# Low parts written over the raw weights: eight slots, half-chunk loads of 512 KB, splits five half chunks ahead

## The chip, the cores and the metric

The kernel runs on one core of a Trainium2 chip. The metric is the time of the device in microseconds (us). TensorE multiplies matrices, VectorE (DVE in the rows), ScalarE (ACT) and GpSimd (POOL) do the rest of the arithmetic, SyncE (SP) issues nearly all loads.

## The reference

Two transformer-like blocks follow each other, in float32, on 256 tokens of 2048 channels. Of their many steps only the matrix products matter here:

- first block: `rmsnorm(x) @ w_in` (q, k, v, gates and convolution inputs), a chunkwise mLSTM over four heads, a gated convolution, two branch products, `merged @ w_out`; then `rmsnorm(h) @ w_up` (2 x 5504 columns), a causal convolution over the tokens with `silu(gate) * val`, and `@ w_down`; a norm at the end;
- second block, with 16 meta tokens put before the 256: `rmsnorm(h) @ w_in` in five parts (a pooling mixer, a recurrent unit with its gates, a gelu part, two gate parts), `merged @ w_out`, and `relu(rmsnorm(h) @ mlp_w1)**2 @ mlp_w2` with 8192 columns, then the last norm.

All weights, some 500 MB, are read once. The products are wanted to float32 accuracy.

## The kernel before

**How a product is computed.** TensorE runs in a reduced float32 format, here `fp32r`. So each operand is split in a high part, rounded to that format, and a low part, the rest: `w = whi + wlo`, `x = xhi + xlo`. A product is three matmuls: `whi*xhi + whi*xlo + wlo*xhi` (lines 552, 553 and 554; 579 to 581 where the 16 meta tokens are in). The tokens are the moving columns (256, or 272), the weights are loaded into the array.

**How the weights come in.** A *group* is 512 output columns (four tiles of 128); a *chunk* is 512 rows of the weights for them, 1 MB; a *half* is half a chunk, 256 rows, and gives 2 x 4 x 3 = 24 matmuls. There are 952 halves in all, numbered through the whole program; "half e" is the last one of a group. A group of a product over 2048 rows has 8 halves. The halves of the phase `up_3` (448 to 463) have three tiles and not four, so 18 matmuls; `down_2` (464 to 487) has 11 row tiles, so six halves a group, the last with one row tile and 12 matmuls. The halves of `pool_in` begin at 488.

SP loads a chunk into one of four buffers of `raw` (`load`, line 411). ScalarE copies a half of it, rounded, into one of four slots of `whi` (`split` of ScalarE, line 869). VectorE subtracts: `wlo = raw - whi` (`split` of VectorE, line 1294). TensorE uses both slots.

**What waits for what.** `chunk_loaded` says that a load has landed; `hi_ready`, `lo_ready` and `half_used` count splits and the halves that TensorE is done with. ScalarE's split of half n waits for its load and for TensorE to be done with half n - 4; VectorE's waits for ScalarE's. A load of chunk c waits for `lo_ready`, that is until the splits of chunk c - 4 are made.

**What sets the order.** Each engine runs its own list, written by one loop that is alike for ScalarE and VectorE (`stream`; `stream_one` where a phase has one group). While TensorE works at half k of a group, the lists have first the split of the half AHEAD = 3 further on, and then step k + 1 of the work on the group before (`follow`): step 0, right after a group's last split, takes the sums out of PSUM on VectorE (lines 1307, 1586), the others are biases, convolutions, gates and the splits of the next operands. In the phases up_x a chain runs over steps 0 to 5: line 1307 on VectorE, biases on ScalarE (1065), the convolution (1619), products (1629, 1633), the high part on ScalarE (1073) and the low part on VectorE (1317). TensorE needs its result in the next phase, for the last quarter of the rows. In `down_2` the work on a group is 1586 on VectorE, 898, 901 and 890 on ScalarE, and 1322 and 1332 on VectorE. So a split stands in one queue with the group work, and each can hold up the other.

In the start the tokens come in four quarters: TensorE turns them (501), VectorE copies them (1345), ScalarE and VectorE make the high and low parts (890, 1332). Behind the second quarter the splits of halves 0 to 3 are done; half 4 comes after the fourth. VectorE's token sum (1364) follows the fourth quarter, and TensorE needs it after half 4 (627). Later in the start a chain of short steps of the mLSTM gates (VectorE 1448 to 1458, with ScalarE between) ends in TensorE's line 702, after half 13, and another in line 750, after half 43.

Of the kernel before, what the change touches and what calls it, by code (L numbers as in the profile page):

```python
# [4 lines left out]
F32 = mybir.dt.float32  # L5
# [6 lines left out]
P = 128  # L12
# [7 lines left out]
CK = 4  # L20
NC = GW * P
HALF = CK // 2 * NC
RAW = 4
SLOTS = 4
AHEAD = 3
HEADS, DQK, DV = 4, 128, 256
GATE_COL = 3072
FF_TILES = 43
# [20 lines left out]
def plan():  # L49
    names = [  # L50
        ("qkvo", 6, 4), ("conv_in", 6, 4), ("mix_gate", 8, 4),
        ("branch_m", 4, 2), ("branch_c", 4, 2), ("out1", 4, 4),
        ("up_0", 8, 4), ("down_0", 4, 4), ("up_1", 8, 4), ("down_1", 4, 4),
        ("up_2", 4, 4), ("up_3", 2, 4), ("down_2", 4, 3),
        ("pool_in", 4, 4), ("lru_in", 4, 4),
    ]
    names += [(name, 0 if name.startswith("gates") else 1, 1 if name[:5] in ("gates", "mix_p") else 4)
              for name in MIXED]
    names += [("lru_gate", 4, 4), ("out2", 4, 4)]
    for q in range(4):  # L60
        names += [(f"mlp1_{q}", 4, 4), (f"mlp2_{q}", 4, 4)]
    unrolled = ("down_2", "lru_in", "pool_in", "up_3")
    phases, g, c = {}, 0, 0
    for name, groups, chunks in names:
        ph = Phase(name, groups, chunks, name in unrolled)
        ph.g0, ph.c0 = g, c
        g += groups
        if name in MIXED:

            ph.index = int(name[-1])  # L70
            ph.s = ph.g0 % 2 if groups else 0
            ph.g0 -= ph.s
            ph.c0 -= ph.s * chunks
            ph.first = 2 * ph.c0
            c += chunks
        else:
            c += int(groups * chunks)
            assert g % 2 == 0 and c % RAW == 0
        phases[name] = ph
    return phases, g, c  # L80

# [18 lines left out]
def build(nc, a, out):  # L100
    PH, GROUPS, CHUNKS = plan()
    ctx = ExitStack()
    with ctx:
# [8 lines left out]
            return sems[name]  # L112


        raw = sb("raw", [P, RAW, CK * NC])
        whi = sb("whi", [P, SLOTS, HALF], F32R)
        wlo = sb("wlo", [P, SLOTS, HALF], F32R)
        h = sb("h", [P, NT, T])

# [97 lines left out]
        mask = work[:, 8336:8336 + T]  # L217
        onecol = sb("onecol", [P, HEADS, HEADS])

        chunk_loaded = [sem(f"chunk_loaded_{r}") for r in range(RAW)]  # L220
        hi_ready, lo_ready, half_used = sem("hi_ready"), sem("lo_ready"), sem("half_used")
        psum_freed = sem("psum_freed")


        STARTS_AT_FOUR = ("squared", "squares_summed")
        STARTS_AT_ONE = ("merged", "lru_out", "ff_split", "mlp_split")
        GATE_CHUNKS = [PH[f"gates_{q}"].c0 for q in range(4)]

# [62 lines left out]

            return int(4 * ph.chunks)

        def gates_loaded_by(c):

            return sum(1 for gate in GATE_CHUNKS if gate <= c and gate % RAW == c % RAW)

        def chunk_value(ph, i, loc):  # L300


            if isinstance(i, int):
                c = (2 * ph.c0 + HB(ph) * i + loc) // 2
                return 16 * (c // RAW + 1) + 16 * gates_loaded_by(c)
            first = ph.c0 // RAW + (HB(ph) // 2 // RAW) * i
            return 16 * (first + loc // 2 // RAW + 1) + 16 * gates_loaded_by(ph.c0 + loc // 2 % RAW)

        def last_of_all(ph, i, loc):

# [87 lines left out]
        def _(sp):  # L398
# [5 lines left out]

            def load(c, c_slot, dst_cols, src):

                if not (isinstance(c, int) and c < RAW):
                    sp.wait_ge(lo_ready, 2 * c - 2 * RAW + 2)
                kt, n = src.shape[1], src.shape[2]
                dst = raw[:, c_slot % RAW, :].rearrange("p (k n) -> p k n", n=dst_cols)[:, 0:kt, 0:n]  # L410
                sp.dma_start(dst, src).then_inc(chunk_loaded[c_slot % RAW], 16)

            def load_group(ph, body, i, s):

# [18 lines left out]
            for ph in PH.values():  # L433
                if ph.name.startswith("gates"):

                    sp.wait_ge(lo_ready, 2 * ph.c0 - 2 * RAW + 2)
                    r, q = ph.c0 % RAW, ph.index
                    for s, w in enumerate((W_ga, W_gx)):
                        sp.dma_start(raw[:, r, s * HALF:(s + 1) * HALF].rearrange("p (k n) -> p k n", n=256),
                                     w[:, 4 * q:4 * q + 4, :]).then_inc(chunk_loaded[r], 16)  # L440
                elif ph.name in MIXED:
                    load_group(ph, 0, 0, ph.s)
                elif ph.unroll or ph.name == "qkvo":
# [407 lines left out]
        def _(ac):  # L851
# [9 lines left out]
            def split(ph, i, loc):  # L861
# [1 line left out]

                hc = 2 * ph.c0 + HB(ph) * i + loc
                n = half_number(ph, i, loc)
                ac.wait_ge(chunk_loaded[n // 2 % RAW], chunk_value(ph, i, loc))
                if not (isinstance(hc, int) and hc < SLOTS):
                    ac.wait_ge(half_used, 1 + hc - SLOTS + 1)
                A(whi[:, n % SLOTS, :], raw[:, n // 2 % RAW, n % 2 * HALF:(n % 2 + 1) * HALF], ACT.Copy)\  # L869
                    .then_inc(hi_ready, 1)  # L870

            def scaled(ph, i, s):
# [51 lines left out]
            for q in range(4):  # L924
# [2 lines left out]
                    ac.wait_ge(sem("first_cols_copied"), 1)  # L927
                ac.wait_ge(sem("x_copied"), 2 * q + 2)
                high(q, lambda t: col("norm_mix_g", t))
                if q < 2:  # L930
                    split(PH["qkvo"], 0, 2 * q)
                    split(PH["qkvo"], 0, 2 * q + 1)

# [342 lines left out]
        def _(ve):  # L1276
# [13 lines left out]
            def split(ph, i, loc):  # L1290

                n = half_number(ph, i, loc)
                ve.wait_ge(hi_ready, 2 * ph.c0 + HB(ph) * i + loc + 1)
                V.tensor_tensor(wlo[:, n % SLOTS, :], raw[:, n // 2 % RAW, n % 2 * HALF:(n % 2 + 1) * HALF],  # L1294
                                whi[:, n % SLOTS, :].bitcast(F32), ALU.subtract).then_inc(lo_ready, 1)

            def summed(ph, i, s, tiles=GW):

# [51 lines left out]
            for q in range(4):  # L1350
# [6 lines left out]
                    ve.sem_inc(psum_freed, 1)  # L1357
                    ve.wait_ge(sem("x_copied"), 2)
                low_operand(0, q, lambda t: col("norm_mix_g", t))
                if q < 2:  # L1360
# [575 lines left out]
```

## Time and profile before

| what | value |
|---|---|
| median of 3 runs | 2727.91 us (2727.62 to 2731.25) |
| profiled execution | 2727.69 us |
| its span | 2725.9 us |
| TensorE busy | 2680.0 us, 98% |
| VectorE busy | 1701.7 us, 62% |
| ScalarE busy | 1295.1 us, 48% |
| mean granted clock of TensorE | 0.994 |
| moved by DMA | 503.31 MB, 185 GB/s |

The span reaches from the first to the last instruction; the profiled execution's own time has a little more around it. Matmuls overlap in the pipeline, so their durations add up to more than their share of time; how far apart they start tells more. PEclk is the clock granted to TensorE as a share of 2.4 GHz.

### The profile page before, as it was taken

Reading aid. Unit: us, or ns where it says so; the run is one execution under the profiler, and the core shown is the slowest. Engines: PE = TensorE matmul, PEld = TensorE weight load, DVE = VectorE, ACT = ScalarE, POOL = GpSimd, SP = SyncE. Lnnn points to the kernel's source line nnn. Section 1 sums busy time; section 2 is a strip of 40 time slices with the busy share of each in tenths; the row PEclk is TensorE's granted clock in tenths of the full one; section 3 lists DMA queues with packets and bytes.
Section 4 is the critical chain, followed back from the end, with each engine's and each line's share of the span. In section 5 each row is a group of like instructions: output and inputs, shape, how many; then the busy total and the mean of one; then the engine's idle time right before and its main releaser. Section 6 shows DMA issues by size and latency. Waiting matters only on the chain.

```text
span 2725.9 us, 53269 instructions
## 1 busy us (share of the span) xinstructions
PE 2680.0 (98%) x23108; PEld 2663.5 (98%) x23108; DVE 1701.7 (62%) x1727; ACT 1295.1 (48%) x1458; POOL 1.8 (0%) x14
## 2 busy tenths in 40 slices
PE   7999999999999999999989999999999999999998
PEld 6999999999999999999989999999999999999998
DVE  4555564566767467656786687676665455565565
ACT  4444544444554355435553456664444344343443
POOL 0000000000000000000000000000000000000000
PEclk9999999999999999999999999999999999999999
DMA  5445555555555555565545555555565665556653
GB/s 194 152 148 195 190 196 188 198 186 198 183 192 191 196 185 189 196 195 176 174 141 183 179 174 186 195 192 186 186 200 188 197 189 196 190 186 200 189 194 112
DMA packets 257822, 503.31 MB, mean 185 GB/s; under 512 B 10150, under 2 KB 19038, under 8 KB 257630
## 3 DMA queue, kind: packets, MB, share of 16 engines
q1 hardware_dynamic: 255348, 500.50, 55.8%
q8 instruction: 136, 2.23, 0.3%
q10 hardware_dynamic: 2298, 0.26, 0.1%
q14 instruction: 40, 0.33, 0.0%
HBM read 498.63 MB, written 2.10 MB: 184 GB/s over the span
## 4 chain that ended last, share of the span: by engine, by line
PE 92%; DVE 5%; ACT 2%; issue 1%; ACTq 0%; DVEq 0%
PE psum L553 28%; PE psum L554 27%; PE psum L552 27%; PE psum L579 2%; PE psum L580 2%; PE psum L581 2%; DVE wlo L1294 1%; ACT whi L869 1%; DVE work L1322 0%; PE psum L550 0%; DVE work L1619 0%; DVE hn L1332 0%; ACTq L858 0%; ACT work L1065 0%; PE psum L792 0%
## 5 line engine op out<-in xcount | busy, mean ns | idle before, releaser
L1294 DVE TENSOR_TENSOR wlo<-raw,whi 128x1024 fp32r<-128x1024 f32 x952 | 1159.9, 1223 | 936.0 <-ACT whi L869 935.0
L869 ACT ACTIVATE whi<-raw 128x1024 fp32r<-128x1024 f32 x952 | 1004.6, 1059 | 1248.6 <-PE psum L554 1136.0
L553 PE MATMUL psum<-hn,whi 128*128 128x256 f32 x4448 | 1235.5, 278 | 0.0
L554 PE MATMUL psum<-hn,wlo 128*128 128x256 f32 x4448 | 1231.6, 277 | 0.0
L552 PE MATMUL psum<-hn,whi 128*128 128x256 f32 x4378 | 1214.8, 277 | 10.3 <-DVE wlo L1294 10.3
L553 PEld LDWEIGHTS psum<-hn,whi 128*128 128x128 f32 x4448 | 838.3, 188 | 0.1
L552 PEld LDWEIGHTS psum<-hn,whi 128*128 128x128 f32 x4378 | 825.0, 188 | 13.6 <-issue 10.9
L554 PEld LDWEIGHTS psum<-hn,wlo 128*128 128x128 f32 x4448 | 838.0, 188 | 0.0
L553 PE MATMUL psum<-act,whi 128*128 128x256 f32 x2544 | 707.5, 278 | 0.0
L552 PE MATMUL psum<-act,whi 128*128 128x256 f32 x2496 | 692.4, 277 | 12.7 <-DVE wlo L1294 8.1
L554 PE MATMUL psum<-act,wlo 128*128 128x256 f32 x2544 | 704.7, 277 | 0.0
L552 PEld LDWEIGHTS psum<-act,whi 128*128 128x128 f32 x2496 | 471.1, 189 | 13.9 <-DVE wlo L1294 8.6
L553 PEld LDWEIGHTS psum<-act,whi 128*128 128x128 f32 x2544 | 480.3, 189 | 0.0
L554 PEld LDWEIGHTS psum<-act,wlo 128*128 128x128 f32 x2544 | 480.3, 189 | 0.0
L579 PE MATMUL psum<-hn,whi 128*128 128x272 f32 x512 | 149.0, 291 | 0.0
L580 PE MATMUL psum<-lo,whi 128*128 128x272 f32 x512 | 148.3, 290 | 0.0
L581 PE MATMUL psum<-hn,wlo 128*128 128x272 f32 x512 | 147.7, 288 | 0.0
L579 PEld LDWEIGHTS psum<-hn,whi 128*128 128x128 f32 x512 | 97.1, 190 | 0.0
L581 PEld LDWEIGHTS psum<-hn,wlo 128*128 128x128 f32 x512 | 97.0, 190 | 0.0
L580 PEld LDWEIGHTS psum<-lo,whi 128*128 128x128 f32 x512 | 96.9, 189 | 0.0
L1307 DVE TENSOR_TENSOR work<-psum,scale 128x1024 f32<-128x1024 f32 (+2 forms) x52 | 63.1, 1214 | 21.7 <-PE psum L554 21.7
L1619 DVE SCALAR_TENSOR_TENSOR work<-work,cols 128x256 f32<-128x256 f32 x172 | 71.9, 480 | 1.7
(228 smaller groups left out, 1050.3 us busy)
## 6 DMA issues: line engine op xcount, KB each, us to landing
raw<-in_w_in SPq DMA_DIRECT2D x160, 1024.0 KB, 5.1
raw<-in_mlp_w SPq DMA_DIRECT2D x128, 1024.0 KB, 5.2
raw<-in_w_up SPq DMA_DIRECT2D x80, 1024.0 KB, 5.0
raw<-in_w_down SPq DMA_DIRECT2D x40, 1024.0 KB, 5.1
raw<-in_w_out SPq DMA_DIRECT2D x32, 1024.0 KB, 5.1
raw<-in_w_branch_m SPq DMA_DIRECT2D x8, 1024.0 KB, 5.0
raw<-in_w_branch_c SPq DMA_DIRECT2D x8, 1024.0 KB, 5.0
raw<-in_w_up SPq DMA_DIRECT2D x8, 768.0 KB, 4.4
```

What stands on the lines that cost most here:

```text
L552: mm(o, hi[:, kk, w], both[:, 0, :], start=first and m % 2 == 0, stop=False)
L553: mm(o, hi[:, kk, w], both[:, 1, :], start=False, stop=False)
L554: last = mm(o, lo[:, kk, w], both[:, 0, :], start=False, stop=end and (m % 2 == 1 or m == tiles - 1))
L579: mm(o, hi[:, kk, w], hn[:, kt, MAIN - META:MAIN + T], start=(kt == 0), stop=False)
L580: mm(o, hi[:, kk, w], lo2[:, kt, :], start=False, stop=False)
L581: last = mm(o, lo[:, kk, w], hn[:, kt, MAIN - META:MAIN + T], start=False, stop=(kt == NT - 1))
L869: A(whi[:, n % SLOTS, :], raw[:, n // 2 % RAW, n % 2 * HALF:(n % 2 + 1) * HALF], ACT.Copy)\
L1294: V.tensor_tensor(wlo[:, n % SLOTS, :], raw[:, n // 2 % RAW, n % 2 * HALF:(n % 2 + 1) * HALF], whi[:, n % SLOTS, :].bitcast(F32), ALU.subt ...
L1307: V.tensor_tensor(dst, summed(ph, i, s, tiles), over_tiles(stream_scale, tiles), ALU.mult)\
L1619: last = V.scalar_tensor_tensor(up_conv[s][:, m, :], up_pad[s][:, m, k:k + T], dcol(f"ffn_w{k}", t), up_conv[s][:, m, :], ALU.mult, ALU.add)
```

## The change

`raw` becomes eight slots of a half (512 KB each) and `whi` and `wlo` become eight slots as well. `raw` is allocated for a moment only, so `wlo` takes the same place in SBUF: VectorE's split writes the low part over the raw weights that it reads. The three together take as much as before. Since a slot of `raw` is now also the slot of `wlo`, its load waits until TensorE is done with the half that was there (`half_used`), and no more for the split. Each load is one half, so there are 952 loads and not 480. Splits run five halves ahead (AHEAD = 5); in the start the splits of halves 4 and 5 move ahead of the fourth quarter of the tokens. For the halves of up_3 and the last half of each group of down_2 the splits touch the filled part alone (`PARTIAL`, `filled`).

```diff
-RAW = 4
-SLOTS = 4
-AHEAD = 3
+SLOTS = 8
+AHEAD = 5
...
-        raw = sb("raw", [P, RAW, CK * NC])
         whi = sb("whi", [P, SLOTS, HALF], F32R)
+        with ExitStack() as early:
+            raw = sb("raw", [P, SLOTS, HALF], F32, early)
         wlo = sb("wlo", [P, SLOTS, HALF], F32R)
...
+        PARTIAL = {}
+        for half in range(2 * PH["up_3"].c0, 2 * PH["up_3"].c0 + 16):
+            PARTIAL[half] = (2, 3 * P)
+        for g in range(4):
+            PARTIAL[2 * PH["down_2"].c0 + 6 * g + 5] = (1, NC)
+
+        def filled(t, ph, i, loc):
+
+            half = 2 * ph.c0 + HB(ph) * i + loc if isinstance(i, int) else -1
+            if half not in PARTIAL:
+                return t
+            kt, n = PARTIAL[half]
+            return t.rearrange("p (k n) -> p k n", n=NC)[:, 0:kt, 0:n]
...
             def load(c, c_slot, dst_cols, src):
-                if not (isinstance(c, int) and c < RAW):
-                    sp.wait_ge(lo_ready, 2 * c - 2 * RAW + 2)
-                kt, n = src.shape[1], src.shape[2]
-                dst = raw[:, c_slot % RAW, :].rearrange("p (k n) -> p k n", n=dst_cols)[:, 0:kt, 0:n]
-                sp.dma_start(dst, src).then_inc(chunk_loaded[c_slot % RAW], 16)
+                for e in range(2):
+                    rows_here = src[:, 2 * e:min(2 * e + 2, src.shape[1]), :]
+                    kt, n = rows_here.shape[1], rows_here.shape[2]
+                    slot = (2 * c_slot + e) % SLOTS
+                    if not (isinstance(c, int) and 2 * c + e < SLOTS):
+                        sp.wait_ge(half_used, 1 + 2 * c + e - SLOTS + 1)
+                    dst = raw[:, slot, :].rearrange("p (k n) -> p k n", n=dst_cols)[:, 0:kt, 0:n]
+                    sp.dma_start(dst, rows_here).then_inc(half_loaded[slot], 16)
...
-                ac.wait_ge(chunk_loaded[n // 2 % RAW], chunk_value(ph, i, loc))
+                ac.wait_ge(half_loaded[n % SLOTS], loaded_value(ph, i, loc))
                 if not (isinstance(hc, int) and hc < SLOTS):
                     ac.wait_ge(half_used, 1 + hc - SLOTS + 1)
-                A(whi[:, n % SLOTS, :], raw[:, n // 2 % RAW, n % 2 * HALF:(n % 2 + 1) * HALF], ACT.Copy)\
+                A(filled(whi[:, n % SLOTS, :], ph, i, loc), filled(raw[:, n % SLOTS, :], ph, i, loc), ACT.Copy)\
                     .then_inc(hi_ready, 1)
...
-                if q < 2:
+                if q < 3:
                     split(PH["qkvo"], 0, 2 * q)
                     split(PH["qkvo"], 0, 2 * q + 1)
...
-                V.tensor_tensor(wlo[:, n % SLOTS, :], raw[:, n // 2 % RAW, n % 2 * HALF:(n % 2 + 1) * HALF],
-                                whi[:, n % SLOTS, :].bitcast(F32), ALU.subtract).then_inc(lo_ready, 1)
+                V.tensor_tensor(filled(wlo[:, n % SLOTS, :], ph, i, loc), filled(raw[:, n % SLOTS, :], ph, i, loc),
+                                filled(whi[:, n % SLOTS, :].bitcast(F32), ph, i, loc), ALU.subtract).then_inc(lo_ready, 1)
```

The edit of `if q < 2` stands in both lists, ScalarE's and VectorE's. The loads of the recurrent unit's gates, which came in pairs of 512 KB before, take the new waits too.

## Rows read from the trace of the kernel before

**Rows 1.** Page, busy time by engine: us, share of span, instructions.

```profile
PE 2680.0 (98%) x23108; PEld 2663.5 (98%) x23108; DVE 1701.7 (62%) x1727; ACT 1295.1 (48%) x1458; POOL 1.8 (0%) x14
```

**Rows 2.** Waits of TensorE, whole run: releaser, total us, times, longest.

```profile
PE psum L552 <- DVE wlo L1294: 18.4, 8, 5.6
...
PE psum L552 <- DVE act L1317: 4.7, 3, 3.6
...
PE psum L750 <- DVE rows L1497: 0.6, 1, 0.6
```

**Rows 3.** Timeline of TensorE: start, us, what, idle before and its releaser.

```profile
38.09 0.36 PE L552 MATMUL psum<-hn,whi 128*128 128x256 f32 x1 [3.06 <-DVE wlo L1294]
...
42.52 0.60 PE L627 MATMUL psum<-ident,work 128*128 128x128 f32 x4
...
80.94 0.25 PE L702 MATMUL psum<-ident,rows 4*128 4x4 f32 x2 [3.25 <-DVEq L1459]
...
1347.03 0.58 PE L552 MATMUL psum<-act,whi 128*128 128x256 f32 x1 [3.63 <-DVE act L1317]
...
1370.84 0.58 PE L552 MATMUL psum<-act,whi 128*128 128x256 f32 x1 [3.06 <-DVE wlo L1294]
...
1390.05 0.39 PE L552 MATMUL psum<-act,whi 128*128 128x256 f32 x1 [1.14 <-DVE wlo L1294]
...
1409.27 0.39 PE L552 MATMUL psum<-act,whi 128*128 128x256 f32 x1 [3.85 <-DVE wlo L1294]
```

**Rows 4.** Windows: length, busy by engine, PEclk, DMA share, GB/s.

```profile
38.50:42.00 3.50, 3.50 (x19) 3.50 (x18) 2.85 (x3) 0.12 (x1) 0.00 (x0) 0.51 0.48 132
1345.90:1352.70 6.80, 5.67 (x26) 5.67 (x27) 1.08 (x2) 0.08 (x1) 0.00 (x0) 0.50 0.45 157
1369.70:1376.60 6.90, 5.76 (x27) 5.76 (x28) 6.75 (x6) 2.30 (x3) 0.00 (x0) 0.51 0.68 231
1376.60:1410.00 33.40, 28.41 (x247) 28.02 (x247) 25.26 (x30) 18.52 (x28) 0.00 (x0) 1.00 0.39 134
```

**Rows 5.** Timeline of ScalarE at the steady pace.

```profile
1291.92 1.06 ACT L869 ACTIVATE whi<-raw 128x1024 fp32r<-128x1024 f32 x1 [1.66 <-PE psum L554]
1294.64 1.06 ACT L869 ACTIVATE whi<-raw 128x1024 fp32r<-128x1024 f32 x1 [1.66 <-PE psum L554]
```

**Rows 6.** Timeline of VectorE in the start.

```profile
31.80 1.29 DVE L1345 COPY h<-psum 128x512 f32<-128x512 f32 x2
...
36.46 0.15 DVE L1364 TENSOR_REDUCE work<-work 128x2 f32<-128x8 f32 x1
```

**Rows 7.** Timeline of VectorE ahead of TensorE's wait at 80.94.

```profile
71.94 0.41 DVE L1448 COPY rows<-psum 4x256 f32<-4x256 f32 x1
...
80.76 0.41 DVE L1458 TENSOR_TENSOR rows<-rows 4x256 f32<-4x256 f32 x1
```

**Rows 8.** Timeline of VectorE in up_3 and down_2.

```profile
1297.38 1.22 DVE L1307 TENSOR_TENSOR work<-psum,scale 128x1024 f32<-128x1024 f32 x1 [0.41 <-PE psum L554]
...
1332.69 0.95 DVE L1307 TENSOR_TENSOR work<-psum,scale 128x768 f32<-128x768 f32 x1
...
1346.03 0.95 DVE L1317 TENSOR_TENSOR act<-work,act 128x768 fp32r<-128x768 f32 x1
...
1354.86 1.21 DVE L1586 TENSOR_TENSOR h<-h,psum 128x1024 f32<-128x1024 f32 x1
...
1369.56 4.63 DVE L1294 TENSOR_TENSOR wlo<-raw,whi 128x1024 fp32r<-128x1024 f32 x4
...
1374.10 1.22 DVE L1586 TENSOR_TENSOR h<-h,psum 128x1024 f32<-128x1024 f32 x1
```

**Rows 9.** DMA issues by line: count, KB each, median us to landing.

```profile
work<-in_x SPq DMA_DIRECT2D x4, 512.0 KB, 11.5
raw<-in_gate_a_w SPq DMA_DIRECT2D x4, 512.0 KB, 3.8
raw<-in_gate_x_w SPq DMA_DIRECT2D x4, 512.0 KB, 4.9
```

More of the change, by code:

```diff
@@ L77, in plan @@
             c += int(groups * chunks)
-            assert g % 2 == 0 and c % RAW == 0
+            assert g % 2 == 0 and 2 * c % SLOTS == 0
         phases[name] = ph
@@ L218, in build @@
         onecol = sb("onecol", [P, HEADS, HEADS])
-        chunk_loaded = [sem(f"chunk_loaded_{r}") for r in range(RAW)]
+        half_loaded = [sem(f"half_loaded_{r}") for r in range(SLOTS)]
         hi_ready, lo_ready, half_used = sem("hi_ready"), sem("lo_ready"), sem("half_used")
@@ L226, in build @@
         STARTS_AT_ONE = ("merged", "lru_out", "ff_split", "mlp_split")
-        GATE_CHUNKS = [PH[f"gates_{q}"].c0 for q in range(4)]
         for ph in PH.values():
@@ L294, in HB, with loaded_value @@
             return int(4 * ph.chunks)
-        def gates_loaded_by(c):
-            return sum(1 for gate in GATE_CHUNKS if gate <= c and gate % RAW == c % RAW)
-        def chunk_value(ph, i, loc):
+        def loaded_value(ph, i, loc):
             if isinstance(i, int):
[L304 to L307, printed above, removed]
+                return 16 * ((2 * ph.c0 + HB(ph) * i + loc) // SLOTS + 1)
+            return 16 * (2 * ph.c0 // SLOTS + HB(ph) // SLOTS * i + loc // SLOTS + 1)
+        PARTIAL = {}
[9 more added lines that the diff above has]
+            return t.rearrange("p (k n) -> p k n", n=NC)[:, 0:kt, 0:n]
         def last_of_all(ph, i, loc):
@@ L434, in _ @@
                 if ph.name.startswith("gates"):
-                    sp.wait_ge(lo_ready, 2 * ph.c0 - 2 * RAW + 2)
-                    r, q = ph.c0 % RAW, ph.index
+                    q = ph.index
                     for s, w in enumerate((W_ga, W_gx)):
-                        sp.dma_start(raw[:, r, s * HALF:(s + 1) * HALF].rearrange("p (k n) -> p k n", n=256),
-                                     w[:, 4 * q:4 * q + 4, :]).then_inc(chunk_loaded[r], 16)
+                        sp.wait_ge(half_used, 1 + 2 * ph.c0 + s - SLOTS + 1)
+                        slot = (2 * ph.c0 + s) % SLOTS
+                        sp.dma_start(raw[:, slot, :].rearrange("p (k n) -> p k n", n=256),
+                                     w[:, 4 * q:4 * q + 4, :]).then_inc(half_loaded[slot], 16)
                 elif ph.name in MIXED:
@@ L1359, in _ @@
                 low_operand(0, q, lambda t: col("norm_mix_g", t))
-                if q < 2:
+                if q < 3:
                     split(PH["qkvo"], 0, 2 * q)
```

## The prediction

> **What bounds the kernel now.** I read the page first: TensorE is busy 2680.0 us of a span of 2725.9 us [rows 1], so only some tens of us can be had, and only where TensorE stands still or runs slowly. Next the waits of TensorE: VectorE's splits (L1294) end 18.4 us of its idle time in 8 places and VectorE's L1317 ends 4.7 us in 3, the longest 3.6 and so the other two about 0.5 each [rows 2]. Third the timeline of TensorE at those places [rows 3]. The waits lie in two stretches: 3.06 us at 38.09 and 3.25 us at 80.94 in the start, and 3.63, 3.06, 1.14 and 3.85 us from 1347 to 1410, where the phase down_2 runs. (5.6 us of the 18.4 is the wait for the very first split, which the change does not touch.) Fourth, the windows show what a long wait costs afterwards: the clock is at half (0.51, the 1.2 GHz level) for 3.5 us right after the wait at 38.09, for 6.8 us around 1347 and 6.9 us around 1370 [rows 4]; windows like the first stand behind 80.94 and 1409.27. Behind the 1.14 us wait at 1390.05 the clock stayed up [rows 4]. At half clock TensorE does half the work, so a drop costs 1.7 us after a short window, and (6.8 - 1.1)/2 = 2.85 or (6.9 - 1.1)/2 = 2.9 us after a long one (the 1.1 us in them is idle time). Without the first split, the waits for VectorE come to 18.4 - 5.6 + 4.7 + 3.2 + 0.6 = 21.3 us [rows 2, 3], the drops to 1.7 + 1.7 + 2.85 + 2.9 + 1.7 = 10.9 us. That is the pot; the rest of the time is matmuls, which stay as they are.
>
> The pace: ScalarE's split of a half chunk follows each half that TensorE ends, and two of these stand 2.72 us apart [rows 5]. A half has 24 matmuls; a half of up_3 has 18, so 2.04 us; the last half of each group of down_2 has 12, so 1.36 us.
>
> **Part by part.** *Slots and order.* Instructions on TensorE, and the order on ScalarE and VectorE, stay the same, but at each place in that order the split is of a half two further on. A split costs 1.06 us on ScalarE [rows 5] and 1.14 us on VectorE when four follow each other (4.63 us for four, the last one 1.22) [rows 8]. The new output lies over the input. In-place work costs no more: L1586 writes h over h in 1.22 us, as a split does [rows 8]. I cost that at 0, the bounds being 0 and 0.
>
> *The wait of the loads.* Before, a load waited for a split; now the load of half n waits until TensorE is done with half n-8, and the splits of half n wait for it. Behind it on SP stand only later loads; behind the waiting split on ScalarE and VectorE stands all their other work. A load of 512 KB took 3.8 us alone and 4.9 us when another was just ahead of it [rows 9]; I take 4.3, because one load per 2.72 us lies between these two cases. The far bound is 11.5 us, what the four loads of x took in the rush of the start [rows 9]. So half n is ready 4.3 + 1.06 + 1.22 = 6.6 us after TensorE ends n-8, while TensorE needs it 7 x 2.72 = 19 us after: no wait in the steady state. Before, ready meant 2.3 us after the end of n-4, 3 x 2.72 = 8.2 us ahead of the need; spare time rises from 5.9 to 12.4 us. The first work on a finished group stands on VectorE behind the split of half e+5 (e is the group's last half), ready 6.6 us after the end of e-3, when 8.2 us remain: it is not held up until a load takes over 5.9 us. SP issues 952 loads in place of 480; they hide behind TensorE. The first eight need no wait, as the first four did before.
>
> *The start, 38.09.* Splits of halves 4 and 5 now come before VectorE's copy and low operand of the last quarter of x. VectorE is free for them at 31.8, where its copy began; two splits at 1.14 take until about 34.0. Half 3 ends at 38.09 - 3.06 = 35.0, so half 4 starts there, and the wait of 3.06 us and the drop of 1.7 us go. But the work behind is late: the copy (1.29 us) moves from 31.80 to 34.0, and all that follows from it, down to the token sum (L1364, 0.15 us), by as much and a hop, from 36.46 to 38.75 [rows 6]. TensorE ends half 4 at 37.8, and what follows is L627, which needs that sum: a new wait of 1.2 us. L627 starts at about 38.95 in place of 42.52 [rows 3]: 3.6 us gained (3.06 + 1.7 - 1.2). Bounds: 2.0 (the new wait drops the clock too) and 4.8 (no new wait).
>
> *The start, 80.94.* TensorE waits there for a chain on VectorE that starts with L1448 at 71.94 and ends with L1458 at 81.17 [rows 7], 9.2 us of work in a row. L1448 stands behind split 14, and that had to wait for TensorE's half 10; its successor, split 16, needs only the load that follows half 8. From the end of half 8 to L702 TensorE has five halves, 13.6 us, and small transposes of some 2.4 us. It gets to L702 at 80.94 - 3.25 - 3.6 = 74.1 now, so half 8 ends at 58.1, split 16 is ready 6.6 us on, at 64.7, and L1448 can begin at about 65.2 and the chain end at 74.5. 0.4 us of wait are left and no drop. Gain 3.25 - 0.4 + 1.7 = 4.55 us. Bounds 2 and 5.
>
> *Small waits*, of 0.6 us by L750 [rows 2] and less: 0.9 us gained; bounds 0 and 1.2.
>
> *up_3.* From the end of up_2 (L1307 at 1297.38) to the same step for up_3's second group at 1332.69 are 35.3 us [rows 8], with VectorE as the bound. TensorE's own need is 16 x 2.04 = 32.6 us. Of the 16 splits in between eleven now touch 768 elements a row, not 1024; a 128x768 operation took 0.95 us and not 1.22 [rows 8], 0.27 less each. VectorE's own work comes to 31.7 us, and the last split ahead of the step waits for its load: half 460 ends at 26.5, and 6.6 us on is 33.1. So 2.2 us are gained. The 14.3 us from there to the end of L1317 (1346.03 + 0.95) are a serial chain over ScalarE and VectorE; its order is unchanged, so the wait at 1347 (3.6 us) and its drop stay. Gain 2.3 us; bounds 0 and 6.5 (that wait loses its drop and part of its length).
>
> *down_2.* Here VectorE is the bound: its step per group runs from 1354.86 to 1374.10, 19.2 us [rows 8], while TensorE needs 5 x 2.72 + 1.36 = 15.0. The third split after the step begins ends only 15.9 us later (1369.56 + 1.22) [rows 8], since a long step stands ahead of it. Before, that was half e+6, wanted after five halves, at 13.6; with the step begun 0.8 us after the group's end that is the wait of 3.06 us at 1370.84 [rows 3]. Now it is half e+8, wanted at 17.7: no wait in the first round. The deficit of 4.2 us a round still adds up: in the second round half 483 is ready at 35.0 and wanted at 32.7 (2.3 us of wait), in the third half 489 at 54.3 against 50.3 (4.0 us, and by its size a drop of 1.75 us); in the fourth the halves of pool_in have 272 columns for 256 (I take 3.0 us), matmuls of a norm stand between them, and nothing is late. The shorter splits of each group's sixth half count 0: VectorE waits there for ScalarE anyway. New loss 8.05 us, old loss 3.06 + 2.9 + 1.14 + 3.85 + 1.75 = 12.7: gain 4.65 us. Bounds 2 (both waits drop the clock) and 9.
>
> *Sum.* 3.6 + 4.55 + 0.9 + 2.3 + 4.65 = 16.0 us. The profiled execution took 2727.69 us (span 2725.9 and 1.8 us around it); 2727.69 - 16.0 = 2711.7. The median of the runs lies 0.2 us above that execution, so 2712. With the bounds of all parts the gain is 6 to 26.5 us: 2701 to 2722.
>
> A rule against the change: the Trainium skill, "DMA: Bandwidth & Descriptors", section Bandwidth, asks for transfers of at least 1 MiB, and its section on the anatomy of one DMA gives an estimate of 2.0 us plus bytes over 436 GB/s, 3.2 us for 512 KB. By that figure the sum would stay, as 3.2 is below the 5.9 us from which a load holds anything up. The second of the two loads above landed 1.1 us of duration after the first and not 3.8, so the trace bears out overlapping loads, and the rule would bind only if each load had to end before the next.
>
> **Rivals.** *Full gain*: the wait at 1347 and the waits left in down_2 shrink below what drops the clock. Price: 2.85 + 1.75 us of drops, and some 5 us of wait: about 2702. For it: spare time doubles. Against: those waits hang on VectorE's own 19.2 us per group and on the 14.3 us chain, which two more slots do not shorten. Chance 0.12.
>
> *Loads late*: they take about 8 us, between the two rows. Then split 16 is 3.7 us later, the gain at 80.94 and the small ones go, and up_3 loses 1.5 us. 3.6 - 1.5 + 4.65 = 6.8 us remain: 2721. For it: a load starts later than before, when its slot is really free. Against: 3.8 and 4.9 us. Chance 0.16.
>
> *Slower*: loads take 11.5 us as those of x did. The place is the first work on each finished group, which then stands 11.5 + 2.3 - 8.2 = 5.6 us behind a split. Where TensorE has no spare time this comes out whole: the two boundaries with waits of 0.5 us by L1317 (5.6 us and a drop of 1.7 us each, 14.6), up_3 (26.5 + 13.8 - 35.3 = 5 us), the chain before 80.94 (6 us). Less 3.6 and 4.65 that is 17 us more: 2745. It decides from a load of about 9 us, between 6.8 us won at 8 and 17 lost at 11.5. Its extreme, with no overlap between loads, would be 952 x 3.8 = 3618 us. Against both: x was loaded beside thousands of small packets, which only the start has. Chance 0.08 together.
>
> *Nothing to see*: the stalls only change owners in the start and in down_2, 2725. Chance 0.04.
>
> **Numbers.** The forecast, 2707 to 2717, has 0.60. About 0.2% (5.5 us) is what can be told from no change. Faster: 0.60 + 0.12 + 0.10 of the late loads = 0.82. Same: 0.05 of these, 0.01 of the slower case, 0.04 = 0.10. Slower: 0.08. The range 2702 to 2723 holds 0.60, two thirds of the full gain, and 0.13 of the late loads: 0.81.
>
> **What would show it.** Right: no wait at half 4, a wait of about 1 us at L627 or its token sum, under 1 us at L702, no clock drop before 100 us; in the 1300s L1317's wait of 3 to 4 us and its drop still there, no wait in the first round of down_2, two in the next. Loads landing in 4 to 5 us. Wrong: loads over 6 us, splits on ScalarE that wait for DMA while TensorE starves, matmuls with another spacing, or a first split later than before because SP has more to issue.

## The result, and the profile after

The changed kernel took 2718.19 us (median of 5 runs, 2716.23 to 2719.27), the kernel before beside it 2731.25 us (2727.62 to 2733.38): ratio 0.9953, 95% interval 0.9939 to 0.9966. That is 13 us by the medians. The two profiled executions stand 8.4 us apart (2727.69 and 2719.27 us; spans 2725.9 and 2717.5), because the one of before is at the fast end of its runs and the one of after at the slow end. What follows on places and terms is read from these two traces, so it adds up to 8.4 us.

TensorE is busy a little less than before [rows 1], in the page of the changed kernel (us, share of the span, instructions):

```profile
PE 2676.3 (98%) x23108; PEld 2660.4 (98%) x23108; DVE 1686.4 (62%) x1727; ACT 1279.6 (47%) x1458; POOL 1.8 (0%) x14
```

The matmuls are the same; less of them ran at half clock. The waits of TensorE in the changed kernel (releaser, us in total, times, longest). The code is ten lines longer, so L1294 of before is L1304 here, L1317 is L1327, L1586 is L1596, L627 is L637, L702 is L712:

```profile
PE psum L562 <- DVE wlo L1304: 5.8, 1, 5.8
PE psum L532 <- DVE work L1332: 5.3, 1, 5.3
PE psum L562 <- DVE act L1327: 5.1, 3, 4.1
PE psum L559 <- DVE wlo L1304: 2.4, 1, 2.4
PE psum L637 <- DVE work L1374: 2.1, 1, 2.1
PE psum L589 <- DVE wlo L1304: 2.0, 1, 2.0
```

Against [rows 2]: of eight waits for a split three are left, and the 5.8 us one is the very first split. The wait at L702 is gone. Two waits stand in no row of before: 2.1 us for the token sum (L637) and 5.3 us at L532, which adds up the squares for the norm of pool_in. The timeline of TensorE at these places (start, us, what, idle before and its releaser), to be read beside [rows 3]:

```profile
39.12 0.71 PE L637 MATMUL psum<-ident,work 128*128 128x128 f32 x4 [2.06 <-DVE work L1374]
...
75.84 0.28 PE L712 MATMUL psum<-ident,rows 4*128 4x4 f32 x2
...
1339.59 0.39 PE L562 MATMUL psum<-act,whi 128*128 128x256 f32 x1 [4.06 <-DVE act L1327]
...
1380.86 0.33 PE L559 MATMUL psum<-act,whi 128*128 128x128 f32 x1 [2.38 <-DVE wlo L1304]
...
1400.13 0.39 PE L589 MATMUL psum<-hn,whi 128*128 128x272 f32 x1 [2.00 <-DVE wlo L1304]
...
1414.80 5.51 PE L532 MATMUL psum<-work,ones 128*128 128x256 f32 x15 [5.33 <-DVE work L1332]
```

And the windows of the changed kernel, between the first halves and the last norm, in which the clock was at half, with one stretch between them at full clock (1396 to 1410), beside [rows 4] (length, busy by engine, PEclk, DMA share, GB/s):

```profile
39.90:43.30 3.40, 3.40 (x19) 3.40 (x18) 3.40 (x4) 3.40 (x4) 0.00 (x0) 0.50 0.08 29
1340.40:1343.80 3.40, 3.40 (x18) 3.40 (x17) 0.27 (x1) 0.00 (x0) 0.00 (x0) 0.50 0.02 5
1381.30:1384.80 3.50, 3.50 (x18) 3.50 (x18) 3.50 (x4) 0.00 (x0) 0.00 (x0) 0.51 0.16 61
1396.00:1410.00 14.00, 11.47 (x89) 11.03 (x88) 9.86 (x15) 5.35 (x11) 0.00 (x0) 1.00 0.56 172
1412.00:1418.90 6.90, 4.10 (x10) 3.26 (x11) 6.90 (x11) 1.98 (x2) 0.00 (x0) 0.51 0.07 27
183.30:186.70 3.40, 3.40 (x18) 3.40 (x17) 3.23 (x6) 1.19 (x2) 0.00 (x0) 0.50 0.27 105
```

Both kernels have the same 23108 matmuls in the same order, so the start of one and the same matmul can be subtracted. This gives the lead of the changed kernel along the span, and says where it was won and lost:

| stretch (times of before) | lead at its end, us | won in it | predicted |
|---|---|---|---|
| up to 79 us: half 4, token sum | 1.8 | 1.8 | 3.6 |
| L702 and the drop behind it, to 120 | 6.7 | 4.9 | 4.55 |
| to 360: L750, small waits | 5.6 | -1.1 | 0.9 |
| to 1290 | 5.6 | 0 | 0 |
| up_3, to 1353 (with the wait for L1317) | 8.5 | 2.8 | 2.3 |
| down_2 and pool_in until its norm, to 1424 | 15.1 | 6.6 | 4.65 |
| the norm, to 1427 | 7.5 | -7.6 | 0 |
| to the end | 8.4 | 0.9 | 0 |

One line of this table decides the case: the lead stood at 15.1 us, close to the 16.0 of the sum, and 7.6 us of it went within 3 us at one norm. Of the 1.8 us in the first line 0.8 stood already at 30 us, ahead of half 4, where nothing was forecast: the clock rose to full at 22.8 us here and at 24.9 us before. Which places the clock drops at also differs between executions of one kernel, as traces below show, so a term of this table that hangs on a single drop (1.7 us) holds for these two executions only. Loads land, by the page, as they were taken (4.3 us in the prediction; count, KB each, median us to landing), beside [rows 9]:

```profile
raw<-in_w_in SPq DMA_DIRECT2D x320, 512.0 KB, 3.7
raw<-in_mlp_w SPq DMA_DIRECT2D x256, 512.0 KB, 3.7
raw<-in_w_up SPq DMA_DIRECT2D x160, 512.0 KB, 4.3
raw<-in_w_down SPq DMA_DIRECT2D x84, 512.0 KB, 4.3
```

Why the norm takes the lead back is seen on VectorE. Its timeline in the changed kernel, the steps of down_2 (L1596, one per group) and the squares of the last group (L1332), beside [rows 8]:

```profile
1345.62 1.22 DVE L1596 TENSOR_TENSOR h<-h,psum 128x1024 f32<-128x1024 f32 x1 [4.95 <-PE psum L564]
...
1364.86 1.22 DVE L1596 TENSOR_TENSOR h<-h,psum 128x1024 f32<-128x1024 f32 x1
...
1384.14 1.20 DVE L1596 TENSOR_TENSOR h<-h,psum 128x1024 f32<-128x1024 f32 x1
...
1403.41 1.20 DVE L1596 TENSOR_TENSOR h<-h,psum 128x1024 f32<-128x1024 f32 x1
...
1411.03 3.71 DVE L1332 TENSOR_REDUCE work<-work 128x256 f32<-128x1024 f32 x2
```

and the same squares in the kernel before:

```profile
1420.18 3.96 DVE L1322 TENSOR_REDUCE work<-work 128x256 f32<-128x1024 f32 x2
```

The rounds are 19.2 to 19.3 us apart, as before. VectorE enters down_2 9.2 us earlier (1345.62 for 1354.86) and ends the last squares 9.4 us earlier (1414.74 for 1424.14). TensorE came to the norm at 1424.37 before, 0.2 us after these squares and with no wait. Now it comes at 1414.80 - 5.33 = 1409.5, 14.9 us earlier, and stands until VectorE is there: 5.33 us. The window from 1412.00 to 1418.90 above shows the clock at half behind it, with 4.10 us of matmuls in it, 2.05 us more than at full clock.

### The profile page after: what moved, and what is told of

Same layout as the page of the kernel before. It is cut to its first block, busy times and chain, and to the rows that moved or that the text cites. A ratio compares the mean times of both kernels' runs of the same rounds, so it can differ in the third digit from the quotient of the medians.

```text
span 2717.5 us, 54817 instructions
## 1 busy us (share of the span) xinstructions
PE 2676.3 (98%) x23108; PEld 2660.4 (98%) x23108; DVE 1686.4 (62%) x1727; ACT 1279.6 (47%) x1458; POOL 1.8 (0%) x14
## 4 chain that ended last, share of the span: by engine, by line
PE 94%; DVE 3%; ACT 1%; issue 1%; ACTq 0%; DMA 0%; DVEq 0%
PE psum L563 28%; PE psum L564 28%; PE psum L562 28%; PE psum L589 2%; PE psum L590 2%; PE psum L591 2%; DVE wlo L1304 1%; DVE work L1332 0%; PE psum L560 0%; ACT whi L879 0%; DVE hn L1342 0%; ACT hn L900 0%; PE psum L532 0%; PE psum L802 0%; PE psum L804 0%
## 5 line engine op out<-in xcount | busy, mean ns | idle before, releaser
L1304 DVE TENSOR_TENSOR wlo<-raw,whi 128x1024 fp32r<-128x1024 f32 (+1 forms) x952 | 1145.9, 1215 | 756.0 <-ACT whi L879 754.7
L879 ACT ACTIVATE whi<-raw 128x1024 fp32r<-128x1024 f32 (+1 forms) x952 | 989.4, 1052 | 1040.7 <-DMA raw<-in_mlp_w 351.9
L589 PE MATMUL psum<-hn,whi 128*128 128x272 f32 x512 | 148.4, 290 | 2.0 <-DVE wlo L1304 2.0
L1317 DVE TENSOR_TENSOR work<-psum,scale 128x1024 f32<-128x1024 f32 (+2 forms) x52 | 63.1, 1214 | 91.7 <-PE psum L564 91.7
L589 PEld LDWEIGHTS psum<-hn,whi 128*128 128x128 f32 x512 | 96.3, 188 | 2.2 <-DVE wlo L1304 2.2
L1596 DVE TENSOR_TENSOR h<-h,psum 128x1024 f32<-128x1024 f32 x36 | 43.9, 1221 | 72.8 <-PE psum L564 72.8
```

The source lines that it names most:

```text
L589: mm(o, hi[:, kk, w], hn[:, kt, MAIN - META:MAIN + T], start=(kt == 0), stop=False)
L879: A(filled(whi[:, n % SLOTS, :], ph, i, loc), filled(raw[:, n % SLOTS, :], ph, i, loc), ACT.Copy)\
L1304: V.tensor_tensor(filled(wlo[:, n % SLOTS, :], ph, i, loc), filled(raw[:, n % SLOTS, :], ph, i, loc), filled(whi[:, n % SLOTS, :].bitcast( ...
L1317: V.tensor_tensor(dst, summed(ph, i, s, tiles), over_tiles(stream_scale, tiles), ALU.mult)\
L1596: V.tensor_tensor(t, t, summed(ph, i, s), ALU.add).then_inc(psum_freed, 1)
```

## The experiments

Ratios are to the kernel before, measured beside each (its medians 2732.5 to 2733.7 us). The changed kernel has 0.9953, and 0.995 in the last series below. A difference to the changed kernel that comes from two series is less sure than one within the last.

**The norm later.** The adding up of the squares moves from behind the fourth half of pool_in to behind the sixth, with the two steps that use it on ScalarE and VectorE.

```diff
-                    if middle and k == MIDDLE:
+                    if middle and k == MIDDLE + 2:
                         middle()
...
-                if x == MIDDLE + 1:
+                if x == MIDDLE + 3:
...
-                elif x == MIDDLE + 2:
+                elif x == MIDDLE + 4:
```

> The changed kernel with the norm's totals of pool_in (L532) after half 5 of the group, not half 3, and the steps that use them two halves later. Theory A (the 5.3 us wait at L532 and the half clock behind it are only there because TensorE reaches this place before VectorE's fourth round of down_2 is done): two halves of pool_in are 6 us, more than the wait, so both go: 5.3 + 2.1 = 7 us less than the changed kernel, 2711. Theory B (VectorE is behind in its splits as well, so the wait only moves on to the next split): less than 2 us, 2717, and a wait for a split of about 4 us right behind.

Measured 2713.57 us, ratio 0.9941 (0.9925 to 0.9958): 4.6 us below the changed kernel by the medians of the two series. The span of the profile is 2710.5 us, 7.0 less than the changed kernel's. No wait at L532 is left. The last squares come only 0.9 us sooner (1413.86 for 1414.74), but TensorE has two more halves to work at ahead of them, and the same window is at full clock. VectorE's squares, the matmuls of the norm, and the window, all of this kernel:

```profile
1409.87 3.99 DVE L1332 TENSOR_REDUCE work<-work 128x256 f32<-128x1024 f32 x2
...
1415.71 3.62 PE L532 MATMUL psum<-work,ones 128*128 128x256 f32 x16
...
1412.00:1418.90 6.90, 6.90 (x46) 6.54 (x45) 6.90 (x11) 2.83 (x3) 0.00 (x0) 1.00 0.64 196
```

By the same matmuls this kernel is 0.35 us behind the changed one ahead of the norm and 7.0 us ahead of it behind: 7.4 us, which is the wait and the half clock (5.33 + 2.05). So the theory holds: it was the order around that one norm that took the gain of down_2. Elsewhere the two executions differ by drops: this one has 3.4 us at half clock at 76.0 and at 1400.4 us, where the other has none, and none at 39.9 and 183.3.

**The old depth in the new layout.** Eight slots and loads of a half stay; splits run only three halves ahead, and ScalarE's split waits for half n - 4 as before.

```diff
-AHEAD = 5
+AHEAD = 3
...
-                if not (isinstance(hc, int) and hc < SLOTS):
-                    ac.wait_ge(half_used, 1 + hc - SLOTS + 1)
+                if not (isinstance(hc, int) and hc < 4):
+                    ac.wait_ge(half_used, 1 + hc - 4 + 1)
...
-                if q < 3:
+                if q < 2:
```

> The changed kernel with its memory layout, half loads and short splits, but splits again three ahead, held to four slots, and the start's splits as before. Theory A (the gain in the start and in the first rounds of down_2 is the deeper stock): the waits at half 4 (3 us), L702 (3 us) and in the first round of down_2 come back; only the short splits of up_3 are left: 2 to 3 us faster than before. Theory C (smaller loads, or the loads' place, bring the gain): nearly all of it stays, 10 us or more faster than before.

Measured 2730.32 us, 0.9996 (0.9986 to 1.0005). The waits of TensorE for splits are back (15.3 us in 8 places, 18.4 before), and 3.2 of the 3.25 us at L702:

```profile
PE psum L562 <- DVE wlo L1304: 15.3, 8, 5.4
...
PE psum L712 <- DVEq L1469: 3.2, 1, 3.2
```

So the gain comes from the two more halves of stock, with the order at the start that goes with them, and not from the smaller loads or their place. The 2 to 3 us that were expected to remain can't be told from nothing.

**The short splits alone.** The kernel before, with `PARTIAL` and `filled` only.

```diff
-                A(whi[:, n % SLOTS, :], raw[:, n // 2 % RAW, n % 2 * HALF:(n % 2 + 1) * HALF], ACT.Copy)\
+                A(filled(whi[:, n % SLOTS, :], ph, i, loc), filled(raw[:, n // 2 % RAW, n % 2 * HALF:(n % 2 + 1) * HALF], ph, i, loc), ACT.Copy)\
```

> The kernel before with one edit of the change: splits of the filled part alone in up_3 and in the last halves of down_2. Theory A (from up_3 to the norm in pool_in VectorE sets the end): 11 splits of 0.27 us less bring VectorE some 2 to 3 us ahead at the norm, and the kernel 2 to 3 us. Rival (TensorE's stock sets it): under 1 us.

Measured 2728.76 us, 0.9991 (0.9982 to 1.0001): 3.8 us by the medians, an interval that just reaches to no change. A gain of the expected size fits, but neither its sign nor its size is settled. By the same matmuls it makes up 4.8 us on the traced kernel before from 1290 us to the norm, but 6.8 us of that stretch are at half clock, where 17.1 us were, so the splits are not alone in it.

**Loads of a half alone.** The kernel before, each chunk loaded as two halves of 512 KB; the waits for splits stay.

```diff
+                for e in range(2):
+                    rows_here = src[:, 2 * e:min(2 * e + 2, src.shape[1]), :]
...
+                        sp.wait_ge(lo_ready, 2 * c + e - 2 * RAW + 1)
```

> The kernel before with one edit: each 1 MB load is two of 512 KB, each waiting for the split of the half it replaces. Theory A (the size of the loads costs nothing where they hide behind TensorE): within 2 us of before. Rival (the rule of large transfers binds, or SP's issues do): over 5 us slower.

Measured 2733.28 us, 1.0006 (0.9996 to 1.0015). Twice the loads at half the size cost nothing that can be measured: they lie under the matmuls. The Trainium skill, "DMA: Bandwidth & Descriptors", section Bandwidth, asks for at least 1 MiB a transfer; this run does not show a penalty in the time, and the list of TensorE's waits in its trace names no load of weights. The estimate of 3.2 us for 512 KB, which the prediction takes from the section on the anatomy of one DMA of that page of the Trainium skill, stands there for transfers that GpSimd issues; these go from SP and took 3.5 to 4.4 us (medians by source), and the measurement decides.

**Splits 4 and 5 behind the fourth quarter.** The changed kernel with the order of the start put back.

```diff
-                if q < 3:
-                    split(PH["qkvo"], 0, 2 * q)
-                    split(PH["qkvo"], 0, 2 * q + 1)
+                if q != 2:
+                    split(PH["qkvo"], 0, 2 * min(q, 2))
+                    split(PH["qkvo"], 0, 2 * min(q, 2) + 1)
```

> The changed kernel with splits 4 and 5 of the start behind the fourth quarter of the tokens. Theory A (moving them traded the wait at half 4, 3.1 us and a drop of 1.7, for a wait at the token sum, 2.1 us and the same drop): half 4 waits about 3 us again with a drop, the token sum's wait goes: 1 to 2 us slower than the changed kernel. Rival (the whole gain of the start comes from this edit): 5 to 6 us slower, with the wait at L702 back.

Measured 2721.63 us, 0.9966 (0.9956 to 0.9976), 3.4 us above the changed kernel by the medians of the two series, and 2.0 by the spans (2719.5 and 2717.5). The wait at half 4 is back, and the one for the token sum is gone. TensorE, timeline of this kernel:

```profile
38.28 0.55 PE L562 MATMUL psum<-hn,whi 128*128 128x256 f32 x1 [3.31 <-DVE wlo L1304]
```

The wait at L702 has not come back, so the rival is out. What the move is worth is less clear. By the same matmuls this kernel falls 1.0 us further behind the changed one from half 4 to 45 us; the rest of the 2.0 us comes and goes at other places (a drop at 183 us that it lacks, a longer wait for L1327, 5.9 us). So the trace gives 1.0 us at the place itself, the medians up to 3.4, and these two series don't settle it.

**Loads one half later, and two.** The load of half n waits for half n - 7, then n - 6, in the changed kernel. This makes every load late without making it longer.

```diff
-                        sp.wait_ge(half_used, 1 + 2 * c + e - SLOTS + 1)
+                        sp.wait_ge(half_used, 1 + 2 * c + e - SLOTS + 1 + 1)
```

> The changed kernel with every load issued one half later (it waits until TensorE is done with half n-7), as if it took 2.7 us more: 4.3 + 2.7 = 7.0 us. By the prediction's rule (the first work on a finished group is held up by a load of over 5.9 us) that work is 1.1 us late: 1.1 us each at the two boundaries of up_0 and up_1, 2 us in up_3 and some 2 us in the start: 4 to 7 us slower than the changed kernel. Rival (the deep stock hides it all): within 1 us.

> The changed kernel with every load issued two halves later (half n-6), as if it took 9.7 us. By the prediction's rule the first work on a finished group is 3.9 us late: 3.9 us and a clock drop of 1.7 each at two boundaries, 4 us in up_3, 5 us in the start: 17 to 21 us slower than the changed kernel, slower than before. Rival (stock hides it): within 2 us of the changed kernel.

Measured 2733.3 us, 1.0007 (0.9996 to 1.0017), and 2792.32 us, 1.0218 (1.0201 to 1.0235): 15 and 74 us above the changed kernel by the medians. Both are far more than either theory gave. In the first the loads land in 3.5 to 3.7 us, so nothing is slow but the permission. The waits are at the places that the prediction named for late loads: the chain before L712, L760, up_3, and the two boundaries, where the lead fell by 0.5 and 0.7 us. The waits of TensorE with one half:

```profile
PE psum L562 <- DVE act L1327: 9.3, 3, 7.0
...
PE psum L712 <- DVEq L1469: 3.4, 1, 3.4
...
PE psum L760 <- DVE rows L1507: 1.4, 1, 1.4
```

and with two:

```profile
PE psum L562 <- DVE act L1327: 16.3, 4, 8.3
PE psum L802 <- ACT misc L1162: 10.3, 4, 3.6
...
PE psum L712 <- DVEq L1469: 6.7, 1, 6.7
PE psum L532 <- DVE work L1332: 5.7, 3, 3.8
...
PE psum L688 <- ACT misc L1003: 5.1, 2, 2.6
PE psum L760 <- DVE rows L1507: 4.9, 1, 4.9
```

The second list has places that the expectation left out (L802, L688), where TensorE needs a step of ScalarE that stands behind a split. By the same matmuls the second is 32 us behind the changed kernel at 192 us already: many chains of the start are held up, and the clock drops at four places on the way (its mean clock is 0.986, the changed kernel's 0.995). One reason why a late permission reaches so many places stands on ScalarE. Before, its splits waited for TensorE to be done with a slot, and no load of weights is in its list of waits; in the changed kernel they wait for their loads already. ScalarE's longest entries, of the kernel before and then of the changed one:

```profile
ACT whi L869 <- PE psum L554: 1136.0, 701, 7.8
ACT whi L869 <- PE psum L581: 111.9, 59, 2.6
```

```profile
ACT whi L879 <- DMA raw<-in_mlp_w: 351.9, 218, 4.0
ACT whi L879 <- DMA raw<-in_w_in: 318.0, 189, 5.5
```

So wherever a split waits for its load, a later load moves all that ScalarE does behind it. A load that waits for TensorE is also held up by every wait of TensorE, which a longer load would not be, so these runs price a late permission; a longer transfer itself wasn't tried.

**The token sum later.** TensorE's spread of the token sum moves one chunk on, ahead of the gate logits.

```diff
-                elif x == 4:
-                    spread_total()
                 elif x == 5:
+                    spread_total()
                     gate_logits()
```

> The changed kernel with the matmuls of the token sum (L637) one half later, ahead of the gate logits. Theory A (the 2.1 us wait there and its drop are a new wait that the moved splits made, and what follows on VectorE stands behind loads that follow TensorE, so it moves along): 3 to 3.8 us faster than the changed kernel. Rival (the chain before L702 is VectorE's own and ends when it did): the wait shows up again at L702, under 1 us faster.

Measured 2718.34 us, 0.9947 (0.993 to 0.9963): nothing gained by the medians. The wait at L637 and its drop are gone, which is 3.4 us of lead at 43 us and 3.6 at 183, and L712 has no wait, so the rival's place is wrong. But the wait for the last activations of up_3 grew and took most of it back. In this execution a split on ScalarE waits 3.25 us for a load of w_down, ahead of the chain to that wait. ScalarE and TensorE in this kernel (its code is one line shorter):

```profile
1321.67 1.58 ACT L878 ACTIVATE whi<-raw 128x1024 fp32r<-128x1024 f32 x2 [3.25 <-DMA raw<-in_w_down]
...
1338.19 0.58 PE L562 MATMUL psum<-act,whi 128*128 128x256 f32 x1 [6.24 <-DVE act L1326]
```

In the first trace of the changed kernel no split from 1300 to 1340 us waits more than 1.6 us for its load. Of the lead 0.4 us remained, and 0.2 behind the norm.

**Both moves, beside one move and the changed kernel on one chip.**

> The changed kernel with both moves: the norm of pool_in two half chunks later, and the spread of the token sum one chunk later. Theory A (TensorE is ahead of VectorE and ScalarE in the last block, and what is won ahead of it is given back there): the chain that hands over the last activations of up_3 near 1339 us takes back what the token's move won, so this comes within 1 us of the kernel with the later norm alone, about 2713 us. Rival B (the token's move was worth its 3.4 us and only the wait at the norm of pool_in hid it): with that wait gone the gain comes through, 2 to 3.5 us below the kernel with the later norm alone, about 2710.5 us.

> The kernel with the later norm alone, beside the one with both moves and the changed kernel on one chip. Theory A (the wait at the norm of pool_in and the clock drop behind it cost 5 to 7 us): 5 to 7 us below the changed kernel. Rival (VectorE's rounds set the end of that stretch, so that the wait only moves): 2 us or less below it.

> The changed kernel itself, for the two others of this call: 2718 to 2720 us, 0.9953 of the kernel before.

| kernel | median, us | runs | ratio |
|---|---|---|---|
| changed | 2719.34 | 2718.1 to 2722.59 | 0.995 (0.9936 to 0.9964) |
| norm later | 2713.27 | 2712.09 to 2714.17 | 0.9931 (0.9917 to 0.9945) |
| norm and token sum later | 2712.04 | 2711.57 to 2712.95 | 0.9925 (0.9912 to 0.9939) |

The later norm is worth 6.1 us beside the changed kernel, within what the theory gave. The two profiles show the same by the same matmuls: 5.3 us of lead ahead of the norm and 11.4 behind it. In this profile of the later norm 1.5 us of a new wait are in that, at L589 for a later step of the norm on VectorE (L1667), so a part of the old wait can move. The later norm was not tried on the kernel before; its trace has no wait there to win. The token sum adds 1.2 us, a little more than theory A and less than rival B, and the runs of the two overlap: it is small, and not settled. Why it is worth less than the 3.4 us that it wins early is not settled either. Two things bear on it. In the two profiles of the kernel with the later norm alone the wait at L637 was only 1.0 and 1.6 us and no drop followed, so there was less to win there. And a second profile of the changed kernel, with no edit at all, has a wait for L1327 of 6.14 us in place of 4.06, again behind a late load of w_down. ScalarE and TensorE of that execution:

```profile
1324.98 1.58 ACT L879 ACTIVATE whi<-raw 128x1024 fp32r<-128x1024 f32 x2 [2.85 <-DMA raw<-in_w_down]
...
1341.50 0.58 PE L562 MATMUL psum<-act,whi 128*128 128x256 f32 x1 [6.14 <-DVE act L1327]
```

So one profile of the kernel with the later token sum can't say whether the edit or the landing of a load made that wait longer. Both moves together are the best version here, 7.3 us below the changed kernel and 21.7 below the kernel before.

## Why the prediction was right or wrong

The time, 2718.19 us, lies 6 us above the forecast of 2712, outside the likeliest case's own 2707 to 2717, and inside the range. That the lead came to 15.1 us ahead of the norm, so near the 16.0 of the sum, is partly luck: the start and the small waits brought 3.8 us less than forecast and the other terms about 2.8 more.

**The start, 38.09: mechanism right, mis-sized.** Half 4 started without a wait, and the new wait for the token sum came where it was forecast. It was 2.06 us for 1.2, because TensorE was earlier (half 4 began at 34.07 for 35.0; the clock had risen earlier in the very first half), and the sum itself came about when forecast, at 38.91 for 38.75. The clock then dropped for 3.4 us. That is the case of the lower bound, "2.0 (the new wait drops the clock too)", and the sign "no clock drop before 100 us" missed. The stretch won 1.8 us for 3.6; without the 0.8 us that the earlier rise of the clock gave, the term itself is 1.0 us (3.06 + 1.7 - 2.06 - 1.7), below its bound, and putting the splits back lost the same 1.0 us at this place.

**The start, 80.94: right.** 4.9 us for 4.55. The chain began at 66.69 for a forecast 65.2, and TensorE came at 75.84 for 74.1 without a wait. No drop followed in this execution; in one with the later norm and in the one with both moves the clock fell at 76 us for 3.4 us, also without a wait. The timeline of VectorE, first and last step of the chain, beside [rows 7]:

```profile
66.69 0.40 DVE L1458 COPY rows<-psum 4x256 f32<-4x256 f32 x1
...
75.52 0.41 DVE L1468 TENSOR_TENSOR rows<-rows 4x256 f32<-4x256 f32 x1
```

**Small waits: wrong in sign in these two executions.** The 0.64 us at L750 went, but the clock dropped behind that place for 3.4 us without any idle time, which it did not do in the traced execution of the kernel before. That took 1.7 us; the term is -1.1 for 0.9. It is no sure cost of the change: the traces of the later norm, of both moves and of the splits put back have no drop there, and the runs with the old depth, with the short splits alone and with loads of a half alone, which all keep the old order of splits, do have one. The second trace of the changed kernel and the one of the later token sum have it too.

**up_3: right, with some luck.** 2.8 us for 2.3. From the end of up_2 to the second group's step VectorE took 33.6 us, forecast 33.1, 35.3 before; the chain behind it still ends in a wait for L1327. 1.8 of the 2.8 us are the chain's: the wait ended 7.44 us earlier than before, with 5.64 us of lead ahead of up_3. The other 1.0 is the drop behind that wait, which the prediction left as it was: it lasted 3.4 us, not 6.8, in this execution, and 6.8 in five of six others with this order of splits (the late loads aside). VectorE, the two steps, beside [rows 8]:

```profile
1291.74 1.23 DVE L1317 TENSOR_TENSOR work<-psum,scale 128x1024 f32<-128x1024 f32 x1 [3.13 <-PE psum L564]
...
1325.31 0.95 DVE L1317 TENSOR_TENSOR work<-psum,scale 128x768 f32<-128x768 f32 x1
```

**down_2: the step that failed.** The first three rounds went in kind as worked out: no wait in the first, 2.38 us in the second (2.3 forecast), 2.00 in the third (4.0). The drop came behind the second wait and not behind the third; the 1.7 us that it takes from TensorE shorten the third wait, which the sum left out. So the new loss was 2.38 + 1.7 + 2.00 = 6.1 us for 8.05, and the lead rose by 6.6 us for 4.65. The failed step is the sentence on the fourth: "matmuls of a norm stand between them, and nothing is late". Those matmuls need the squares of the last group, which VectorE makes at the end of its fourth round. The prediction let the deficit of 4.2 us a round add up for the splits only, and took the norm for time that VectorE has, where it is the point at which TensorE must wait for VectorE itself. With the squares 9.4 us earlier than before, and TensorE just behind them before, 9.4 + 0.2 us was the most that could be left at the first matmul of that norm, whatever TensorE won in down_2; the half clock took 2.1 more. The runs with the norm later show it: 6.1 us less beside the changed kernel.

**Late loads: place right, price too small.** The prediction put the point at which the rival turns to a loss at a load of about 9 us. With landings of 3.5 to 3.7 us, permission one half later, 2.72 us, makes an effective 6.2 to 6.4 us and took the whole gain; two halves make about 9 us and cost 60 us against before. The rule "not held up until a load takes over 5.9 us" fits at the two boundaries, where one half cost 0.5 and 0.7 us. The error is in summing five places once each, and few of the drops behind them: with one half the chain before L712 and its drop cost 6.5 us, and with two there are further chains of short steps in the start, in the gates of the recurrent unit and at the norms.

**The base.** The sum was set against 2727.7 us, the profiled execution and the first median. The kernel before took 2731 to 2734 us in the later series; from 2731.25 the sum would give 2715, so by medians the miss is 3 us, and by the two profiled executions 7.6. That it is only 3 us by medians is luck. In the 19 runs of the kernel before beside the loads of a half the time goes with the mean clock, from 2726.57 us at 0.996 to 2736.21 us at 0.990; the traced execution had 0.994. So most executions of this kernel lose more to half clock than the one that the sum was worked out on, and that the change saves it stands in no term. The run with the short splits alone has the old code in the start, and there its drop behind the wait at L702 lasts 10.2 us, where it lasted 3.4 in the trace of the kernel before, and a second one follows the wait at L750. By the same matmuls these two cost it 4.3 us against the traced execution. Its windows:

```profile
79.90:90.30 10.40, 9.20 (x35) 8.01 (x36) 3.73 (x5) 1.40 (x3) 0.00 (x0) 0.51 0.61 202
192.60:196.00 3.40, 3.40 (x16) 3.17 (x16) 0.38 (x1) 0.00 (x0) 0.00 (x0) 0.50 0.83 266
```

## What to carry to other kernels

A deeper buffer lets the fast engine run ahead inside a stretch that a slower one sets, but that lead is a loan: at the first point where the fast engine needs a result of the slower one, it is called in, down to what the slower engine itself has gained. Here that was seen at one norm. So follow the lead of both engines separately to the next such point, and if its place in the order is free, move it back by as many units of work as the buffer grew (two halves here). Price a late buffer at every chain that stands behind a wait for it, not only at the ones that show a wait today.

## What the runs showed of the hardware

The clock fell to 0.50 at 183.30 with TensorE busy for all of the 5.3 us ahead and without an idle wait. What the engine did just before was eight matmuls whose stationary operand has four rows, 1.99 us of them; before the change a 0.64 us wait stood ahead of the same eight. TensorE of the changed kernel:

```profile
180.92 1.99 PE L760 MATMUL psum<-rows,ident 4*128 4x256 f32 x8
```

Neither the matmuls nor the wait settles whether the clock falls there. In the second profile of the kernel with the later norm the same eight stand without a wait too, and the clock is at 1.00 from 24 to 1330 us. With the wait of 0.64 us it stayed up in the traced kernel before and fell in the run with the short splits alone (the window at 192.60 above). What decides it is not shown.

The wait for the token sum was 2.06 and 1.9 us, with a drop, in the two executions of the changed kernel, and 1.0 and 1.6 us, without one, in two of the kernel with the later norm. At half clock the matmuls of the norm at 1414.80 started 0.43 us apart, at full clock before 0.21 to 0.22.
